# A build-time list scheduler in place of hand-set release positions in a fused attention and convolution layer

### What is the reference?

```python
def mixer_layer(x, w_in, rel_bias, conv_w, conv_b, w_out):
    proj = jnp.einsum('bsd,de->bse', x, w_in)                 # 1024 -> 8 groups of 512
    q, k, v, z_a, bg, cg, h, z_c = jnp.split(proj, 8, axis=-1)
    y_att = chunk_attention(heads(q), heads(k), heads(v), rel_bias) * jax.nn.silu(z_a)
    y_conv = short_gated_conv(bg, cg, h, conv_w, conv_b) * jax.nn.silu(z_c)
    y = jnp.concatenate([y_att, y_conv], axis=-1)
    return jnp.einsum('bse,ed->bsd', y, w_out)

def reference(x, ln0_g, ln0_b, w_in, rel_bias, conv_w, conv_b, w_out, ln_g, ln_b):
    x = layer_norm(x, ln0_g, ln0_b)
    for l in range(DEPTH):                                    # DEPTH = 1
        h = mixer_layer(x, w_in[l], rel_bias[l], conv_w[l], conv_b[l], w_out[l])
        x = layer_norm(ALPHA * x + h, ln_g[l], ln_b[l])
    return x
```

### What was edited?

The program no longer appends instructions to queues in the order in which they are released. Every operation becomes a node with its engine, its dependencies and an assumed duration. `schedule` gives each node the latest start that keeps TensorE's program order unbroken (`alap`), then plays the program forward: whenever an engine is free, it takes, of the nodes that are ready, the one with the earliest `alap`. TensorE keeps its order. `late`, `bgq`, `bg_step`, `quiet`, `ln0_plan`, `out_plan` and the cast positions go. Weight loads and casts are entered ahead of the first projection; table scaling moves from GpSimd to ScalarE, and the attention normalisation of block 0 from VectorE to GpSimd.

```diff
+LAT = 0.1
+DMA_MB = 0.3
+def t_act(n, ptr=0):
+    return 0.165 + 0.00083 * n + 0.115 * ptr
+def t_dve(n, rate=1.0):
+    return 0.15 + n / 960.0 / rate
...
+    def dma(self, eng, fn, key, reads=(), writes=(), mb=0.5, tr=False):
+        us = 1.15 if tr else 0.36
+        self._add(eng, fn, reads, writes, us, 2.2 if tr else 1.7 + mb / DMA_MB, key, -mb if tr else mb)
...
+    def schedule(self, start):
+        nodes = self.nodes
+        t = start
+        for n in nodes:
+            n["alap"] = 1e9
+            if n["eng"] == "pe":
+                n["alap"] = t
+                t += n["us"]
+            else:
+                n["alap"] = t + 60.0
+        succ = [[] for _ in nodes]
+        for k in range(len(nodes) - 1, -1, -1):
+            n = nodes[k]
+            for d in n["deps"]:
+                succ[d].append(k)
+                nd = nodes[d]
+                gap = 0.0 if n["eng"] == "pe" and nd["eng"] == "pe" else nd["lat"] + LAT
+                nd["alap"] = min(nd["alap"], n["alap"] - gap)
...
+            if e == "pe":
+                k = pe[pi]
+                pi += 1
+            else:
+                k = min((k for k in avail[e] if ready[k] <= s + 1e-6), key=lambda k: (nodes[k]["alap"], k))
+                avail[e].remove(k)
+            n = nodes[k]
+            free[e] = s + n["us"]
+            end = s + n["lat"]
...
     def scale_tab(v, nm):
-        P.op("pool", lambda e: e.tensor_scalar(out=v[:], in0=v[:], scalar1=ALPHA, scalar2=None, op0=ALU.mult),
-             reads=[nm], writes=[nm])
+        P.op("act", lambda e: e.activation(out=v[:], in_=v[:], func=AF.Copy, scale=ALPHA),
+             reads=[nm], writes=[nm], us=t_act(D))
...
-        late(ZD, lambda: P.op("dve", lambda e: e.scalar_tensor_tensor(
+        P.op("dve", lambda e: e.scalar_tensor_tensor(
             out=gate[:, b % 2, t, :], in0=tz[:], scalar=1.0, in1=mm[i][:, :], op0=ALU.add, op1=ALU.mult),
-            reads=["tz", "mm%d" % i], writes=["gate%d_%d" % (b % 2, t)], us=0.69))
+            reads=["tz", "mm%d" % i], writes=["gate%d_%d" % (b % 2, t)], us=0.69)
...
-        bgq(pos_now[0] + 4, pos_now[0] + 12, [lambda: tap(1, 1), lambda: tap(0, 0)] + ([] if last else [lambda: conv_fin(cc)]))
+        tap(1, 1)
+        tap(0, 0)
+        if not last:
+            conv_fin(b, cc)
...
-                    late(7 if j <= 5 else 11, lambda j=j: near_bias(pair, j))
+                    near_bias(pair, j)
...
-        eng = "dve" if b == 0 else "pool"
+        eng = "pool"
...
-            quiet.append((base[0] + z + 0.30 * S + 2, base[0] + z + 0.30 * S + 7))
-            quiet.append((base[0] + z + 1.35 * S - 2, base[0] + z + 1.35 * S + 3.5))
...
         if b == 0:
-            for t in range(TPB):
-                if nxt is not None:
-                    bgq(8 * (7 + 1.8 * t) + base[0], 8 * (9 + 2.2 * t) + base[0],
-                        [lambda t=t: ln0_stats_k(1, t, 0),
-                         lambda t=t: (ln0_stats_k(1, t, 1), ln0_aggr(1, t), late(2, lambda: second_T(t)))])
...
+                for t in range(TPB):
+                    ln0_stats_k(1, t, 0)
+                    ln0_stats_k(1, t, 1)
+                    ln0_aggr(1, t)
+                    second_T(t)
                 for kc in range(8):
-                    at(8 * 19.5, lambda kc=kc: second_affine(kc))
-            k = 0
-            while cast_done[0] + k < len(stream):
-                at(8 * CU * k, lambda: cast_done[0] < len(stream) and cast_next())
-                k += 1
...
+                    second_affine(kc)
...
+    def weight_stream():
+        for g in (0, 1, 3, 2, 4, 5, 6, 7):
+            for k in range(4):
+                cast_w(early if g in (0, 1, 3) else late_bufs, w_in_d[g, k],
+                       w_in_sb[:, 2 * k:2 * k + 2, g * 512:(g + 1) * 512], "w_in%d_%d" % (g, k))
...
+        for kc in range(8):
+            cast_w(late_bufs, w_out_d[kc * 128:(kc + 1) * 128, :], w_out_sb[:, kc, :], "w_out%d" % kc)
```

More of the change, by code:

```diff
@@ L19 @@
 NTB = 512
-ZD = 3
-CU = 0.85
 TPB = 4
@@ L32 @@
 PTW = 64 * sum(NQ)
+LAT = 0.1
[4 more added lines that the diff above has]
+    return 0.15 + n / 960.0 / rate
 class Prog:
     def __init__(self):
-        self.q = {e: [] for e in ENGS}
+        self.nodes = []
         self.res = {}
-        self.dma_cnt = {}
-        self.clk = 0.0
-        self.dve_free = 0.0
+        self.keys = {}
     def _deps(self, reads, writes):
-        deps = []
+        deps = set()
         for r in reads:
@@ L46, in _deps @@
             if st and st[0] is not None:
-                deps.append(("raw", st[0]))
+                deps.add(st[0])
         for w in writes:
@@ L51, in _deps, with _commit @@
                 if st[0] is not None:
-                    deps.append(("waw", st[0]))
-                for ev in st[1].values():
-                    deps.append(("war", ev))
+                    deps.add(st[0])
+                deps.update(st[1])
         return deps
-    def _commit(self, ev, reads, writes):
+    def _commit(self, n, reads, writes):
         for r in reads:
-            st = self.res.setdefault(r, [None, {}])
-            st[1][ev[1]] = ev
+            self.res.setdefault(r, [None, set()])[1].add(n)
@@ L76, in dma @@
[L76 to L87, removed]
@@ L89, in wait_all @@
-    def wait_all(self, eng, names):
[L90 to L104, removed]
-        for e in ENGS:
[L106 to L109, removed]
+            self.res[w] = [n, set()]
@@ new lines, in _add @@
+    def _add(self, eng, fn, reads, writes, us, lat, key=None, mb=0.0):
+        n = len(self.nodes)
+        deps = self._deps(reads, writes)
+        if key is not None:
+            if key in self.keys:
+                deps.add(self.keys[key])
+            self.keys[key] = n
+        self.nodes.append(dict(fn=fn, eng=eng, deps=sorted(deps), us=us, lat=lat, key=key, mb=mb, mark=False,
+                               tag="%s<-%s" % (",".join(writes), ",".join(reads))))
+        self._commit(n, reads, writes)
@@ new lines, in op @@
+    def op(self, eng, fn, reads=(), writes=(), us=0.2):
+        self._add(eng, fn, reads, writes, us, us + (0.17 if eng == "pe" else 0.0))
+    def dma(self, eng, fn, key, reads=(), writes=(), mb=0.5, tr=False):
+        us = 1.15 if tr else 0.36
+        self._add(eng, fn, reads, writes, us, 2.2 if tr else 1.7 + mb / DMA_MB, key, -mb if tr else mb)
+    def wait_all(self, eng, names):
+        self.last = (eng, sorted(self._deps((), names)))
+    def schedule(self, start):
[16 more added lines that the diff above has]
+                nd["alap"] = min(nd["alap"], n["alap"] - gap)
+        left = [len(n["deps"]) for n in nodes]
+        ready = [0.0] * len(nodes)
+        free = {e: 0.0 for e in ENGS}
+        avail = {e: [] for e in ENGS}
+        pe = [k for k, n in enumerate(nodes) if n["eng"] == "pe"]
+        pi = 0
+        order = {e: [] for e in ENGS}
+        dmaq = 2.0
+        for k, n in enumerate(nodes):
+            if not left[k] and n["eng"] != "pe":
+                avail[n["eng"]].append(k)
+        done = 0
+        while done < len(nodes):
+            best = None
+            for e in ENGS:
+                if e == "pe":
+                    if pi < len(pe) and not left[pe[pi]]:
+                        s = max(free[e], ready[pe[pi]])
+                    else:
+                        continue
+                elif avail[e]:
+                    s = max(free[e], min(ready[k] for k in avail[e]))
+                else:
+                    continue
+                if best is None or s < best[0]:
+                    best = (s, e)
+            s, e = best
+            if e == "pe":
+                k = pe[pi]
+                pi += 1
+            else:
+                k = min((k for k in avail[e] if ready[k] <= s + 1e-6), key=lambda k: (nodes[k]["alap"], k))
[3 more added lines that the diff above has]
+            end = s + n["lat"]
+            if n["mb"] > 0:
+                dmaq = max(dmaq, s + 0.9) + n["mb"] / DMA_MB
+                end = dmaq + 1.2
+            elif n["mb"] < 0:
+                end = max(dmaq, s + 1.15) + 1.0
+                dmaq = max(dmaq, s + 0.15) - n["mb"] * 1.2 / DMA_MB
+            n["start"] = s
+            n["end"] = end
+            order[e].append(k)
+            done += 1
+            for m in succ[k]:
+                ne = nodes[m]["eng"]
+                ready[m] = max(ready[m], s if e == "pe" and ne == "pe" else end + LAT)
+                left[m] -= 1
+                if not left[m] and ne != "pe":
+                    avail[ne].append(m)
+        self.order = order
+        self.span = max(n["end"] for n in nodes)
@@ new lines, in emit @@
+    def emit(self, nc, es, start):
+        self.schedule(start)
+        nodes = self.nodes
+        cnt = {}
+        for e in ENGS:
+            prev = None
+            for k in self.order[e]:
+                n = nodes[k]
+                if e == "pool" and prev is not None:
```

(144 more changed lines are left out.)

218 lines of the change are left out of this document (63 added, 155 removed).

### Where does the old version spend its time?

How to read it: one execution, slowest core, us unless ns; L and a number is a source line. 1 busy time by engine, 2 the same in 40 slices (tenths; PEclk the granted TensorE clock), 3 DMA queues, 4 the chain that set the end, 5 groups by cost and what they waited for, 6 DMA issues and landing times.

```text
span 1419.4 us, 27158 instructions; the slowest of 8 cores (1400.9 to 1419.4 us)
## 1 busy us (share of the span) xinstructions
PE 1322.8 (93%) x8288; PEld 598.0 (42%) x8288; DVE 1018.5 (72%) x1687; ACT 660.8 (47%) x1001; POOL 487.8 (34%) x776
## 2 busy tenths in 40 slices
PE   4869979999999999999999999999999999999985
PEld 2324434444444444444444444444434444444442
DVE  3676865877868687776868777786867868676475
ACT  3524344454543545445443455545453454545542
POOL 4641322333333233333423243332332234233233
PEclk9977878999999999999999999999999999999998
DMA  9882221322212132221223222122332212131011
GB/s 285 299 225 65 70 60 35 86 75 70 80 38 83 64 86 75 82 68 38 79 66 88 75 83 72 34 81 66 86 75 68 82 38 79 66 88 45 9 68 67
DMA packets 125998, 117.14 MB, mean 83 GB/s; under 512 B 103200, under 2 KB 103200, under 8 KB 125728
## 3 DMA queue, kind: packets, MB, share of 16 engines
q1 hardware_dynamic: 125856, 115.40, 28.4%
HBM read 57.69 MB, written 33.55 MB: 64 GB/s over the span
## 4 chain that ended last, share of the span: by engine, by line
PE 70%; DVE 11%; issue 6%; POOL 5%; ACT 4%; DMA 2%; DVEq 0%; POOLq 0%; ACTq 0%; SPq 0%
PE mm L513 34%; PE mm L526 14%; PE mm L623 13%; PE sc L746 4%; PE pv L790 4%; DVE stats L398 2%; POOL ytok L814 1%; POOL rstd L408 1%; DVE xs L652 1%; POOL pvs L807 1%; DVE tz L584 1%; DVE acc L609 1%; DMA g1bc_sb<-w_in 1%; ACT xhb L444 1%; DVE xs L629 1%
## 5 line engine op out<-in xcount | busy, mean ns | idle before, releaser
L513 PE MATMUL mm<-xnT,w_in_sb 128*128 128x512 bf16 x3072 | 760.2, 388 | 48.6 <-DVE yT L591 14.4
L513 PEld LDWEIGHTS mm<-xnT,w_in_sb 128*128 128x128 bf16 x3072 | 286.8, 99 | 374.3 <-issue 139.8
L756 ACT ACTIVATE PT<-sc 128x768 bf16<-128x768 f32 (+1 forms) x336 | 278.2, 878 | 173.9 <-PE sc L746 173.1
L526 PE MATMUL mm<-w_in_sb,xnT 128*128 128x512 bf16 x1024 | 244.2, 386 | 3.0 <-DVE gate L556 1.9
L623 PE MATMUL mm<-w_out_sb,yT 128*128 128x512 bf16 x960 | 236.7, 384 | 0.6 <-DVE xs L629 0.6
L807 POOL TENSOR_TENSOR pvs<-pvs,rden 128x256 f32<-128x256 f32 x120 | 97.7, 814 | 327.8 <-DVE rden L806 181.5
L790 PE MATMUL pv<-vA,PT 128*128 128x65 bf16 x2240 | 200.2, 194 | 10.7 <-DVE PT L777 8.6
L790 PEld LDWEIGHTS pv<-vA,PT 128*128 128x128 bf16 x2240 | 150.7, 98 | 126.9 <-issue 28.6
L526 PEld LDWEIGHTS mm<-w_in_sb,xnT 128*128 128x128 bf16 x1024 | 96.2, 99 | 118.5 <-issue 27.6
L601 ACT ACTIVATE acc<-ubuf,cst_sb 128x512 f32<-128x512 f32 x64 | 52.1, 814 | 194.0 <-DVE ubuf L598 194.0
L609 DVE SCALAR_TENSOR_TENSOR acc<-ubuf,cst_sb,acc 128x512 f32<-128x512 f32 x128 | 100.5, 785 | 45.0 <-ACT acc L601 37.9
(11 more groups left out here) (75 smaller groups left out, 1154.9 us busy)
## 6 DMA issues: line engine op xcount, KB each, us to landing
xs<-x SPq DMA_DIRECT2D x64, 512.0 KB, 4.1
out<-xs SPq DMA_DIRECT2D x60, 512.0 KB, 3.0
xs<-w_in SPq DMA_DIRECT2D x16, 512.0 KB, 10.1
g1bc_sb<-w_in SPq DMA_DIRECT2D x6, 512.0 KB, 9.4
b1bc_sb<-w_in SPq DMA_DIRECT2D x5, 512.0 KB, 8.6
vA<-w_in SPq DMA_DIRECT2D x5, 512.0 KB, 8.2
yT<-ytok SPq DMA_TRANSPOSE x128, 2.3
out<-xs SPq DMA_DIRECT2D x8, 256.0 KB, 2.3
```

What stands on the lines that cost most here:

```text
L513: P.op("pe", lambda e, i=i, kc=kc: e.matmul(mm[i][:, :], lhsT=w_in_sb[:, kc, c0:c0 + 128], rhs=xnT[:, sl, kc, :], start=(kc == 0), stop=(k ...
L526: P.op("pe", lambda e, i=i, kc=kc, t=t, c0=c0: e.matmul(mm[i][:, :], lhsT=xnT[:, sl, kc, t * 128:(t + 1) * 128], rhs=w_in_sb[:, kc, c0:c0 ...
L756: P.op("act", lambda e, x=x, j0=j0, w=w: e.activation(out=PT[:, :, OFF[j0]:OFF[j0] + w], in_=sc[x][:, :, 0:w], func=AF.Exp, scale=0.125), ...
```

### What were the times without the change?

| what | value |
|---|---|
| median of 3 runs | 1408.39 us (1408.3 to 1408.93) |
| the profiled execution's own time | 1421.08 us |
| its span, slowest core (4) | 1419.4 us |
| spans of the other cores | 1400.9 to 1418.6 us |
| PE busy | 1322.8 us, 93% |
| DVE busy | 1018.5 us, 72% |
| ACT busy | 660.8 us, 47% |
| POOL busy | 487.8 us, 34% |
| chain that ended last | PE 70%, DVE 11%, issue 6%, POOL 5%, ACT 4%, DMA 2% |

### Did it help?

The kernel now needs 4.4% less time.

The kernel after takes 1347.54 us (median) against 1408.66 us for the kernel before: ratio 0.956, 95% interval 0.9542 to 0.9579, 61 us less.

The account below looks back on a forecast made before the run. TensorE's matmuls were taken to set the pace in the middle blocks, with the loss at the start. 1408.4 - 28 (start, clock included) + 9 (multiplies over 15 blocks) = 1389 us, 8 times in 10 between 1370 and 1411 us.

Parts of the forecast that it names:

- 9 us lost in the blocks: Over 15 blocks, low-priority operations started ahead of urgent ones and longer waits for probability multiplies: 9 us more allowed.
- at most 3.25 us: Middle blocks: the most a new order could win back per block, beside 81.75 us of matmuls at full clock.
- The 85.0 us that it called a block period: Middle blocks: one block period of 85.0 us, holding 81.75 us of matmuls, with VectorE busy for 63.13 us.
- the windows that kept VectorE's background work away from the probability multiplies: Blocks: quiet windows keeping long VectorE operations out of the probabilities' way; their loss was an argument against the gain.
- 28 of 48 us at the start: Start of the kernel: 34.5 us idle plus about 14 us of low clock, of which 28 us would be gained.
- the 14 us for the low clock: Start, four stretches at granted clock 0.83 to 0.88: about 2.4 + 2.6 + 3.4 + 6.0 us of extra cost.
- the 20 us of idle time and low clock between 160 and 200 us: 160 to 200 us: TensorE busy 26.33 of 40 us, 13.7 us idle, with about 6.0 us for low clock.
- the 29 us between 40 and 120 us: 40 to 120 us: 20.8 us of TensorE idle time, with about 2.4 + 2.6 + 3.4 us for low clock.
- The old stalls on the second block's affine: Start: TensorE's waits on VectorE's affine of the second block's transposed input, put at 7.5 us.
- the end as unchanged: End of the kernel: said to stay as it is, like the steady matmul work, so no gain or loss.
- The other side: 15 blocks each delayed 3 us by low-priority operations, 45 us, start giving only 25 us: 1428 us; slower had chance 0.19.

### Why was the prediction too small, and where it had the wrong sign?

The prediction was 1389 us, a gain of 28 us at the start less 9 us lost in the blocks. The kernel took 1347.54 us.

- **Main cause.** VectorE's queue, ordered by latest start, no longer holds back what TensorE needs next. With the latest start deciding on VectorE alone the kernel took 1364.86 us, 44 of the 61 us; with it on every queue but VectorE's 1551.1 us. The largest single piece is the chain that makes the next block's transposed input (VectorE's normalisation, ScalarE's copy, a DMA transpose). Before, its last transpose landed late for each of blocks 2 to 15: 26.9 us of waits on core 1. Moving that chain forward by hand in the old kernel, with no scheduler, gave 1383.16 us, 26 us less than before. Holding one copy of that chain back in the new kernel, further than it stood in the old one, cost core 1 55.7 us: 35.9 us of waits and 19.4 us lost at half clock behind them.
- **Right: TensorE sets the pace of the middle blocks, and about 3 us per block could be won** (the prediction said at most 3.25 us). Blocks 2 to 15 gave 38.6 us, about 2.8 us each. The 85.0 us that it called a block period is the length of the window it read: on core 1, from block 2's output projection to the one 12 blocks later, the kernel before took 993.0 us, 82.8 us per block, with 26.6 us of idle time, and the kernel after 959.4 us with 3.9 us. The idle time gives 22.7 us of the difference; the other 10.9 us are shorter busy time, 5.1 us of it the half clock, which the bound did not count.
- **Wrong, the step that failed: the blocks were put at a loss of 9 us and their idle time at no gain**, because the windows that kept VectorE's background work away from the probability multiplies were gone and a ready low-priority operation may start just ahead of an urgent one. Measured is a gain of 38.6 us there, a difference of 48 us, more than the whole miss of 41 us. The waits on the multiplies fell, from 8.6 us to 3.5 us on the slowest cores and from 9.3 to 0.8 us on core 1. The 3.25 us of idle time per block were seen, but not what ended them, and the sum put them at nothing without a reason.
- **Why it was not seen.** The list of waits named VectorE's gate multiply in 8 blocks (9.0 us on core 1) and its convolution output in 4 (14.8 us) where TensorE waited for a DMA transpose; the prediction used neither line. With only two positions in ScalarE's and the DMA queue changed, TensorE started while the named operation was still running, and 0.35 us behind the landing, as in all 14 blocks. A wait on several semaphores has to be checked against the landing of its DMA inputs.
- **Mis-sized: 28 of 48 us at the start.** The first block and block 1 gave 18.8 us. The 48 us were too many: the 14 us for the low clock count time in which TensorE stood idle, and on core 0 it ran for 15.6 of those 29.3 us, which loses 7.8 us. Most of the 20 us of idle time and low clock between 160 and 200 us came back: block 1 gained 16.8 us. But the largest part of this was the same chain, a wait of 8.2 us for block 2's input and 1.7 us lost to the clock behind it, not the weight stream. Of the 29 us between 40 and 120 us only 2.0 us had come back by 132 us. The old stalls on the second block's affine (7.1 us on core 1) went, but one of 11.7 us on the v weights came. With the loads of block 1's input held back in the new kernel it fell to 1.9 us and a wait of 10.7 us came 36 matmuls later; the kernel got no faster. With the DMA engines 0.90 to 0.99 busy from 40 to 100 us the order of the bytes moves the waits about.
- **Mis-sized: the end as unchanged.** It gained 5.1 us. 1.5 us of it are a fall of the clock at 1334 us that is gone; no run isolates the rest.
- **The clock was counted at the start alone.** On core 1 of the kernel before it fell five times after 150 us, four times at such a late transpose and once behind a multiply, which cost 8.3 us in sum; four of these, 6.6 us, come after the 200 us that the prediction looked at. In the kernel after there are none between 62 us and the last matmul.
- **The other side did not happen, but it is real:** low-priority operations in front of urgent ones were to cost 45 us and lead to 1428 us. The same program with a choice that ignores the latest start on VectorE does that and takes 1551 us.
- **Left open.** On core 1 the listed waits of TensorE fell from 88.0 to 45.2 us and the time lost by running at the lower clock from 13.4 to 1.3 us, 54.9 of the 62.5 us. The late chain is 26.9 us of these waits and 6.8 us of this clock. The remaining 29 us or so (first block, other waits in block 1 of 0.45 to 3.2 us, multiplies and evacuations, the end) are read from the traces and tied by experiment to VectorE's order only as a whole. That table scaling and block 0's attention normalisation changed engines was not tried by itself; the first block, where both lie, gained 2.0 us in all. Of the 17 us that the other three queues need the latest start for, 7.0 us are lost before the first output projection (138.8 against 131.8 us on core 1); what in them costs the rest was not split further.

### What carries over to other kernels?

Where engines take their work in queue order, order it by the latest start that keeps the bottleneck engine running, not by readiness alone: in this kernel the same scheduler changed the time by -61 us with the first rule and by +143 us with the second, against hand-set delays. When the bottleneck engine shows the same small wait once per block, find every input of that instruction and compare their landing times before believing the named releaser. A late input is paid twice where the clock falls behind the wait.

### What did the runs show of the hardware that was not expected?

- Waits of little more than 2 us were followed by TensorE at half clock (1.2 GHz), but not each time. In the kernel before, core 1, the stretches at the end of a wait of 8.2 us and behind waits of 2.3 and 2.1 us, and then one with a wait of 1.1 us:

```profile
190.00:198.00 8.00, 3.92 (x11) 1.46 (x12) 5.67 (x8) 1.12 (x2) 0.57 (x2) 0.57 0.28 73
443.00:447.00 4.00, 3.99 (x11) 1.52 (x12) 3.90 (x5) 0.12 (x1) 0.03 (x1) 0.57 0.07 16
774.00:778.00 4.00, 3.79 (x10) 1.43 (x11) 3.90 (x6) 0.00 (x0) 0.00 (x0) 0.57 0.07 16
606.00:611.00 5.00, 3.42 (x17) 1.06 (x16) 4.62 (x8) 3.33 (x6) 2.39 (x3) 1.00 0.33 66
```

  The same core stayed at full clock behind a wait of 1.97 us and behind one of 3.20 us, which ended at 165.14 us. With the chain held back in the new kernel, 11 of 14 waits of 2.27 to 3.14 us were followed by a fall and three, of 2.27, 2.36 and 2.45 us, were not. So the length of the wait alone does not decide it.

- An operation can be late by its place in a queue, while its engine has time. ScalarE's copy of 1.04 us, started at 605.11 in the kernel before, had its input at 603.69, but the centre tap in front of it started only at 604.39. The Trainium skill, TensorE: Matmul & The Clock Gate, section "Architectural detail: the array is 16× 32×32, not 1× 128×128", has the queues of ScalarE and VectorE as strictly first in, first out; the trace agrees in this place.
- GpSimd's weight casts took 1.78 us beside VectorE's normalisations, which read two SBUF tiles, and 1.04 us beside its statistics, which read one; and GpSimd stood idle for 4.11 us in front of a tiny operation for the next block, 1.85 us of it with the next weight tile landed at 47.96 us. Kernel after, core 1, GpSimd:

```profile
43.93 1.78 POOL L387 CAST w_in_sb<-vA 128x1024 bf16<-128x1024 f32 x1 [0.19 <-POOL w_in_sb L387]
49.81 0.22 POOL L437 TENSOR_SCALAR rstd<-mv 128x1 f32<-128x1 f32 x1 [4.11 <-DVE mv L435]
...
52.62 1.04 POOL L387 CAST w_in_sb<-xs 128x1024 bf16<-128x1024 f32 x1
```

The Trainium skill, SBUF — State Buffer, section "SBUF: two separate sides", says that VectorE, when it reads two SBUF inputs, and GpSimd contend for a port pair which one of them holds for a whole instruction; the 0.74 us between the two casts fits that.
